# Eight of twelve conditioning blocks moved from TensorE to GpSimd

## What was changed

Blocks 4 to 11 of `w_ada` no longer pass TensorE as blocks. GpSimd loads each in two halves of 1 MB into a slot of its own (slot 3 of the ring, which leaves three for the other weights), multiplies each of its eight parts of 128 x 512 by a column of `cond`, and adds it to a sum of 128 x 512. Each sum has its own place: `gain` for blocks 4 and 5, places of `acc` for 6 to 9, and expert memory for 10 and 11. `gain` is zeroed, and its first row holds the gate part of `b_ada`, so that the sums of 4 and 5 contain it. TensorE keeps the final matmul with ones for each block; those of 4 and 5 come later than before, those of 8 to 11 too. VectorE copies the rows of 4 and 5 where it added them before, and ScalarE no longer copies partial sums. Block 9 begins after the summing matmul of 6, block 10 after `yx`. The bias table of attention, which GpSimd's queue also loads, is issued in the middle of block 4. The first expert weights are loaded after the eighth sum (second half) and after the last use of `wso` 1 (first half).

```diff
 def front_slots():
-    s = [("ada", 0), ("ada", 1), ("top",), ("ada", 2), ("ada", 3), ("bottom",)]
...
+    return {("ada", 0): 2, ("ada", 1): 0, ("top",): 1, ("ada", 2): 3, ("ada", 3): 2, ("bottom",): 0,
+            ("win", 2): 1, ("win", 3): 2, ("wkv",): 0, ("win", 4): 1, ("win", 5): 2,
...
+ADA_SLOT = 3
+ADA_ORDER = (6, 7, 4, 5, 8, 9, 10, 11)
...
+        def load_half(n, half):
+            src = io["w_ada"][ADA_ORDER[n] - 4][:, 2048 * half:2048 * half + 2048]
+            pool.dma_start(ada_w[:, half].rearrange("p k n -> p (k n)"), src).then_inc(ada_half[half], 16)
+
+        def sum_columns(j, between=None):
+            n, out = ADA_ORDER.index(j), ada_sum(j)
+            started = j in (4, 5)
+            for half in range(2):
+                pool.wait_ge(ada_half[half], 16 * (n + 1))
+                for i in range(4):
+                    k = 4 * half + i
+                    w = ada_w[:, half, i]
+                    step(pool.tensor_scalar(w if k or started else out, w, cond[:, k, 0:1], None, ALU.mult))
+                    if k or started:
+                        step(pool.tensor_tensor(out, out, w, ALU.add))
+                    if k == 3 and between:
+                        between()
+                if n + 1 < len(ADA_ORDER):
+                    load_half(n + 1, half)
+            pool.nop().then_inc(acc_ready, 1)
...
+        pool.wait_ge(ada_done, 2)
+        for half in range(2):
+            load_half(0, half)
+        pool.wait_ge(*B.ready("mod", 1))
+        pool.wait_ge(cond_ready, 1)
+        sum_columns(6)
         pool.wait_ge(line_ready, 1)
         pool.dma_start(line_one.rearrange("a (h n) -> (a h) n", h=HEADS), line_sb).then_inc(line_out, 16)
...
+        sum_columns(7, spread_lines)
+        pool.wait_ge(gain_in, 16)
+        sum_columns(4, bias_table)
+        sum_columns(5)
+        sum_columns(8)
+        pool.wait_ge(*B.ready("m", 6))
+        sum_columns(9)
+        pool.wait_ge(*B.ready("yx", 1))
+        sum_columns(10)
+        sum_columns(11)
...
-        def ada(j):
-            w = wait_slot("ada", j)
-            pe.wait_ge(*B.empty("a", j))
-            for k in range(KC):
-                g = k % 4
-                ins = matmul(pe, bank("a", j)[32 * g:32 * g + 32], cond[:, k], w[:, k], k < 4, k >= 4)
-            ins.then_inc(*B.fills("a", j))
...
         def mod_rows(j):
-            pe.wait_ge(ada_in, j - 1)
+            pe.wait_ge(acc_ready, ADA_ORDER.index(j) + 1)
             pe.wait_ge(*B.empty("m", j))
-            matmul(pe, bank("m", j), ones, acc[:, j % 3]).then_inc(*B.fills("m", j))
+            matmul(pe, bank("m", j), ones, ada_sum(j)).then_inc(*B.fills("m", j))
...
-        ada(10)
         gate(1)
+        mod_rows(4)
...
         y_transposes(0)
-        mod_rows(10)
+        mod_rows(5)
         attn_out((2,))
-        ada(11)
...
         x1_transposes(1, 2)
+        mod_rows(10)
         router(1, range(6, KC))
+        mod_rows(11)
...
-                take(TT(v, v, bank("m", j), ALU.add), "m", j)
+                take(dve.tensor_copy(v, bank("m", j)), "m", j)
```

More of the change, by code:

```diff
@@ L135, with __init__ @@
 class Uses:
-    def __init__(self, full, free, names, inc=1, base=None, twice=(), first=0):
+    def __init__(self, full, free, names, inc=1, base=None, twice=(), first=0, places=None):
         n = len(full)
@@ L148, in __init__ @@
             assert name not in self.at, name
-            b = (first + i) % n
+            b = (first + i) % n if places is None else places[name]
             self.at[name] = (b, self.per[b])
@@ L202, in front_banks @@
     u += [("q", t) for t in range(NT)] + [("kv",), ("a", 1), ("qi", 1), ("kw", 0), ("mod", 1), ("qi", 0), ("kw", 1), ("bvec",)]
-    u += [("xbc", 0), ("xbc", 1), ("a", 4), ("kvT",), ("qT", 0), ("qT", 1), ("kiT",), ("m", 4)]
+    u += [("xbc", 0), ("xbc", 1), ("kvT",), ("qT", 0), ("qT", 1), ("kiT",)]
     u += [("kv_up", s, t) for s in range(2) for t in range(NT)]
     u += [("dots", 0, g) for g in range(4)] + [("xbc", 2), ("xbc", 3)]
-    u += [("dots", 1, g) for g in range(4)] + [("a", 5)] + [("kT", t) for t in range(NT)]
@@ L207, in front_banks @@
-    u += [("xbc", 4), ("xbc", 5), ("m", 5)]
-    u += [("S", 0, g) for g in range(4)] + [("z", 0, 0), ("z", 0, 1)] + [("PT", 0, j) for j in range(2)] + [("a", 6)]
+    u += [("dots", 1, g) for g in range(4)] + [("kT", t) for t in range(NT)]
+    u += [("xbc", 4), ("xbc", 5)]
+    u += [("S", 0, g) for g in range(4)] + [("z", 0, 0), ("z", 0, 1)] + [("PT", 0, j) for j in range(2)]
     u += [("O", 0)]
     u += [("S", 1, g) for g in range(4)] + [("ga", 0), ("m", 6), ("ga", 1), ("z", 1, 0), ("z", 1, 1)]
-    u += [("PT", 1, j) for j in range(4)] + [("a", 7)] + [("xT", 0, j) for j in range(2)] + [("O", 1)]
@@ L212, in front_banks @@
-    u += [("xT", 1, j) for j in range(2)] + [("m", 7), ("BT",), ("acum",), ("sums",), ("a", 8)]
-    u += [("cb", c) for c in range(2)] + [("row", 0, j) for j in range(4)] + [("m", 8), ("ga", 2), ("ga", 3)]
+    u += [("PT", 1, j) for j in range(4)] + [("xT", 0, j) for j in range(2)] + [("O", 1)]
+    u += [("xT", 1, j) for j in range(2)] + [("m", 7), ("BT",), ("acum",), ("sums",)]
+    u += [("cb", c) for c in range(2)] + [("row", 0, j) for j in range(4)] + [("ga", 2), ("ga", 3)]
     u += [("state", g) for g in range(SG)]
-    u += [("yi", 0, g) for g in range(SG)] + [("row", 1, j) for j in range(4)] + [("a", 9)]
@@ L216, in front_banks @@
[L216 to L219, removed]
+    u += [("yi", 0, g) for g in range(SG)] + [("row", 1, j) for j in range(4)]
+    u += [("yx", g) for g in range(SG)] + [("ga", 4), ("ga", 5), ("brow",)] + [("yi", 1, g) for g in range(SG)]
@@ L220, in front_banks @@
+    u += [("ga", 6), ("ga", 7), ("m", 4), ("ya", 0), ("ya", 1)] + [("yT", 0, j) for j in range(2)] + [("m", 5)]
+    u += [("ya", 2)] + [("yT", 1, j) for j in range(2)] + [("ya", 3)]
+    u += [("ys", 0), ("m", 8), ("ys", 1), ("ys", 2), ("m", 9), ("ys", 3)]
     u += [("x1", 0, 0), ("x1", 0, 1), ("x1", 1, 0), ("nT", 0, 0), ("nT", 0, 1), ("x1", 1, 1), ("nT", 1, 0), ("x1", 1, 2)]
     u += [("rl", 0), ("rl", 1), ("nT", 1, 1), ("nT", 1, 2)]
-    u += [("cum", t) for t in range(NT)] + [("count",)] + [("hg", j) for j in range(2)]
+    u += [("cum", t) for t in range(NT)] + [("count",), ("m", 10), ("m", 11)] + [("hg", j) for j in range(2)]
@@ L223, in front_banks @@
     return u
 def front_slots():
-    s = [("ada", 0), ("ada", 1), ("top",), ("ada", 2), ("ada", 3), ("bottom",)]
[L229 to L233, removed]
+    return {("ada", 0): 2, ("ada", 1): 0, ("top",): 1, ("ada", 2): 3, ("ada", 3): 2, ("bottom",): 0,
+            ("win", 2): 1, ("win", 3): 2, ("wkv",): 0, ("win", 4): 1, ("win", 5): 2,
+            ("win", 6): 0, ("gate", 0): 1, ("win", 7): 2, ("gate", 1): 0, ("gate", 2): 1, ("gate", 3): 2,
+            ("wo",): 0, ("wso", 0): 1, ("wso", 1): 2, ("wout", 0): 0, ("wout", 1): 1}
@@ L237 @@
+FIRST_PAIR_BANK = len(front_banks()) % BANKS
+ADA_SLOT = 3
+ADA_ORDER = (6, 7, 4, 5, 8, 9, 10, 11)
 WIN_LAST = [("q", 1), ("qi", 0), ("kw", 1), ("xbc", 1), ("xbc", 3), ("xbc", 5), ("z", 0, 1), ("z", 1, 1)]
@@ L418, in __init__ @@
         self.slot_full = self.slots_filled = None
+        self.pool_steps = self.act_steps = self.dve_steps = None
         self.staged_in = ctx.enter_context(nc.semaphore("staged_in"))
@@ L511, in load_by_halves, with load_first @@
         sp.dma_start(dst[:, SLOT:], src[:, SLOT:]).then_inc(self.rest(name), 16)
+    def load_first(self, sp, io, S, used, part):
+        name, cols = ("gu", 0, 0), slice(part * SLOT, (part + 1) * SLOT)
+        sp.wait_ge(*used)
+        sp.dma_start(self.mem.place(S.no(name))[:, cols], self.source(io, name, 0)[:, cols])\
+          .then_inc(*((self.second_in[0], 16) if part else S.fills(*name)))
     def load_when_free(self, sp, io, S, name, used):
@@ L518, in load_when_free @@
         sp.wait_ge(*used[1])
-        sp.dma_start(dst[:, SLOT:], src[:, SLOT:]).then_inc(self.second_in[name[2] // (QUARTERS - 1)], 16)
-        if name[2] == QUARTERS - 1:
-            sp.nop().then_inc(self.rest(name), 16)
+        sp.dma_start(dst[:, SLOT:], src[:, SLOT:]).then_inc(self.second_in[1], 16)
+        sp.nop().then_inc(self.rest(name), 16)
     def load_weights(self, sp, io, S, B, pair, it, skip=0, last=False):
@@ L843, in first_block @@
     B = Uses(bank_full, bank_free, front_banks())
-    S = Uses(slot_full, slot_full, front_slots(), inc=16)
-    BP = Uses(bank_full, bank_free, PAIR_BANKS, base=B.after(), first=1)
+    S = Uses(slot_full, slot_full, front_slots(), inc=16, places=front_slots())
+    BP = Uses(bank_full, bank_free, PAIR_BANKS, base=B.after(), first=FIRST_PAIR_BANK)
     SP = Uses(place_full, place_full, PAIR_SLOTS, inc=16, first=1)
@@ L854, in first_block @@
     tables_in = sem("tables_in")
-    act_step, dve_step = sem("act_step"), sem("dve_step")
+    act_step, dve_step, pool_step = sem("act_step"), sem("dve_step"), sem("pool_step")
     cond_ready = sem("cond_ready")
@@ L874, in first_block @@
```

(141 more changed lines are left out.)

## The program it belongs to

```python
cond = jax.nn.silu(c)
mod = cond @ w_ada[l] + b_ada[l]
sh_m, sc_m, g_m, sh_f, sc_f, g_f = jnp.split(mod[:, None, :], 6, axis=-1)
h = _rms(x, norm_mix[l]) * (1.0 + sc_m) + sh_m
...
x = x + g_m * (mixed @ w_out[l])
h = _rms(x, norm_ffn[l]) * (1.0 + sc_f) + sh_f
x = x + g_f * _moe(h, w_router[l], b_router[l], w_gu[l], b_gu[l], w_dn[l], b_dn[l])
```

## Where the time went without the edit

| what | value |
|---|---|
| time, median of 3 runs | 2022.99 us (2022.2 to 2023.86) |
| the profiled execution | 2021.93 us, span 2020.1 us |
| TensorE (PE) busy over the span | 1944.1 us (96%) |
| VectorE (DVE) busy | 658.2 us (33%) |
| ScalarE (ACT) busy | 406.6 us (20%) |
| GpSimd (POOL) busy | 65.0 us (3%) |
| 100 to 180 us: PE / DVE / ACT / POOL busy | 79.3 / 69.3 / 28.8 / 0.9 us |
| 180 to 320 us: PE / DVE / ACT / POOL busy | 139.8 / 51.4 / 36.5 / 2.9 us |

### One profiled run, no edit

The page is one execution under the profiler, slowest core; times in us unless marked ns, Lnnn a source line. Parts: engine busy times, 40 slices in busy tenths (PEclk is TensorE's granted clock), DMA queues, the critical chain, the costliest instruction groups (busy, mean ns, idle before and its releaser), DMA issues.

```text
span 2020.1 us, 22280 instructions
## 1 busy us (share of the span) xinstructions
PE 1944.1 (96%) x8948; PEld 1107.0 (55%) x8948; DVE 658.2 (33%) x1358; ACT 406.6 (20%) x861; POOL 65.0 (3%) x93
## 2 busy tenths in 40 slices
PE   7999999999989999999989999999999999999998
PEld 3767886333333333333333333766888456778863
DVE  1487513122122122121212222552333435433353
ACT  2134213111110111111101112253211033422110
POOL 0000000000000000000000000110011011001100
PEclk9999999999999999999999999999999999999999
DMA  9754358999999999999999999263543434335440
GB/s 374 271 211 185 133 213 338 417 432 431 431 434 430 433 431 431 434 430 433 431 431 434 430 428 413 74 231 104 168 151 141 167 114 169 123 125 167 139 171 24
DMA packets 93287, 582.19 MB, mean 288 GB/s; under 512 B 4312, under 2 KB 49504, under 8 KB 75680
## 3 DMA queue, kind: packets, MB, share of 16 engines
q1 hardware_dynamic: 91552, 574.65, 70.2%
q0 software_dynamic: 1664, 6.56, 1.0%
HBM read 580.13 MB, written 2.63 MB: 288 GB/s over the span
## 4 chain that ended last, share of the span: by engine, by line
PE 75%; DMA 20%; DVE 3%; ACT 1%; issue 0%; SPq 0%; DVEq 0%; ACTq 0%
PE psum L385 51%; PE psum L730 11%; DMA ring<-w_gu 9%; PE psum L663 9%; DMA work<-w_gu 9%; DMA ring<-w_dn 2%; PE psum L2270 1%; DVE work L1911 1%; PE psum L717 1%; PE psum L701 1%; DMA ring<-w_ada_first 1%; PE psum L1128 0%; PE psum L1170 0%; PE psum L1159 0%; PE psum L619 0%
## 5 line engine op out<-in xcount | busy, mean ns | idle before, releaser
L385 PE MATMUL psum<-normed,ring 128*128 128x256 f32 (+1 forms) x2400 | 498.8, 369 | 0.1
L385 PEld LDWEIGHTS psum<-normed,ring 128*128 128x128 f32 x2400 | 435.6, 191 | 59.2 <-issue 4.4
L663 PE MATMUL psum<-work,normed 128*64 128x512 f32 x1024 | 233.1, 609 | 25.4 <-DMA work<-w_gu 25.4
L663 PE MATMUL psum<-ring,normed 128*64 128x512 f32 x1024 | 234.8, 613 | 23.0 <-DMA ring<-w_gu 22.4
L385 PE MATMUL psum<-work 128*128 128x128 f32 (+7 forms) x1216 | 222.5, 353 | 0.2 <-ACT work L1492 0.2
L385 PE MATMUL psum<-ring,work 128*128 128x512 f32 (+1 forms) x464 | 197.5, 578 | 0.1
L385 PEld LDWEIGHTS psum<-work 128*128 128x128 f32 (+2 forms) x1216 | 147.7, 185 | 84.5 <-issue 73.5
L663 PEld LDWEIGHTS psum<-work,normed 128*64 128x64 f32 x1024 | 77.7, 140 | 178.7 <-issue 176.6
L663 PEld LDWEIGHTS psum<-ring,normed 128*64 128x64 f32 x1024 | 75.3, 141 | 179.6 <-issue 160.9
L385 PE MATMUL psum<-ring,normed 128*128 128x512 f32 (+1 forms) x368 | 152.1, 567 | 0.7 <-PE psum L385 0.4
L385 PEld LDWEIGHTS psum<-ring,work 128*128 128x128 f32 x464 | 87.4, 190 | 100.0 <-issue 98.7
(11 more groups left out here) (339 smaller groups left out, 1377.3 us busy)
## 6 DMA issues: line engine op xcount, KB each, us to landing
work<-w_gu SPq DMA_DIRECT2D x31, 4096.0 KB, 29.8
ring<-w_gu SPq DMA_DIRECT2D x29, 4096.0 KB, 30.0
work<-w_dn SPq DMA_DIRECT2D x15, 4096.0 KB, 30.1
ring<-w_dn SPq DMA_DIRECT2D x14, 4096.0 KB, 30.1
ring<-w_in SPq DMA_DIRECT2D x23, 2048.0 KB, 9.2
ring<-w_up SPq DMA_DIRECT2D x44, 1024.0 KB, 7.1
ring<-w_down SPq DMA_DIRECT2D x10, 2048.0 KB, 7.8
ring<-w_ada SPq DMA_DIRECT2D x8, 2048.0 KB, 8.9
```

What stands on the lines that cost most here:

```text
L385: return pe.matmul(out, lhsT, rhs, start=first, stop=last, **kw)
L663: ins = pe.matmul(b[r], self.hgT[:, 2 * q + k, r], w[:, 2 * k + e, n0:n0 + 512], start=q == 0 and k == 0, stop=q == QUARTERS - 1 and k == ...
```

## Measured

The edit cost 0.62% of the run time.

The changed kernel takes 2034.52 us (median of 6 runs, 2030.67 to 2036.1) against 2021.5 us before (6 runs): a ratio of 1.0062, 95% interval 1.0049 to 1.0074. It is 0.6% slower; 2013.5 us was forecast, and the outcome lies near the 2037 us of the rival.

A forecast was written before the change was run, and what follows sets the result against it. The prediction took TensorE as pacing the first 340 us, except a VectorE chain from 127 to 181 us; 3.9 + 0.7 + 7.7 - 3 = 9.3 us gained gave 2013.5 us, range 2008 to 2036.

The forecast's parts named there:

- the rival: In the VectorE chain, GpSimd's reads block some 25 two-input operations, adding 24 us and ending at 2037 us; slower 0.40.
- the sum: Over the stretches before the experts: 3.9 + 0.7 + 7.7 - 3 = 9.3 us gained.
- GpSimd's time: GpSimd's products estimated at 0.65 us each, about 17 us a block with the steps, 136 us in all.
- Blocks 4 and 5: Ahead of the VectorE chain, taking these blocks off TensorE lets the chain start earlier, 3.9 us.
- The 7.7 us: In TensorE's own stretch from 186 us, the gain from removing blocks 8 to 11.
- The 3 us: Added cost in TensorE's last stretch: summing matmuls of blocks 4 and 5 move there, those of 10 and 11 behind x1.

## Looking back

### Why the prediction was wrong

**The main cause.** GpSimd's arithmetic slowed VectorE just where VectorE sets the pace. With the 128 products and sums left out and all else of the change kept, the kernel took 2006.81 us in place of 2034.52; with the same arithmetic added to the kernel before, on spare memory, 2038.34 in place of 2020.79. In the trace of the changed kernel VectorE's chain of selection, softmax and convolution taps takes 104.4 us, without the arithmetic 83.0 us. TensorE waits for it, 13.8 and 9.9 us at the longest.

**The balance.** In the traces, by the start of the experts' matmuls, the arithmetic costs 25.0 us (354.64 against 329.64): 1.5 us before the chain begins, 21.4 us in it, and 2.1 us behind. The rest of the change gains 15.6 us (345.27 against 329.64). The difference is the 9.4 us lost. By the medians it is 27.7 us of cost, 14.0 to 14.7 of gain and 13.0 of loss.

**The step that failed** was to leave the meeting of VectorE and GpSimd out of the sum and to hold it only as the rival, because no row of the kernel before showed the two engines in such operations at one time. The sum gave the change 9.3 us of gain and the meeting no cost. The rival had some 25 VectorE operations wait for one of GpSimd, 24 us, and ended at 2037 us. Measured were 21.4 us in the chain, of which 12.7 us are in the 12 groups of convolution taps (a tensor_scalar and three taps each): the first six groups took 12.0 us before (137.90 to 149.93) and take 18.4 us now (144.08 to 162.45), and the other six the same. In most groups the tensor_scalar takes 0.25 us longer and one of the three taps 0.88 us. That 2037 us came so near is partly luck. From the softmax's logits on, where the prediction counted its waits, the chain grew by 14.6 us (65.0 against 50.4 without the arithmetic). The other 6.8 us lie ahead of them, in a stretch where TensorE had set the pace before; and the 2013.5 us to which the 24 were added were 6.7 too many.

**GpSimd's time was put too low.** A product of 128 x 512 was estimated at 0.65 us from a memset; it takes 1.56 us undisturbed, more than a sum at 1.27. A block takes 23.5 us (45.02 to 68.5) and not 17. So GpSimd was at work almost without a break from 45 to 212 us and covered the whole chain, and GpSimd was held up as well: a product at 165.34 us, while VectorE added two tensors for 2.29 us, took 3.69. The sums were still in time: the last was done at 285 us, and its matmul stands behind 340 us. Lateness was never the trouble.

**What the forecast had right, and too low.** The forecast gave the change 9.3 us; without the arithmetic the kernel gained 14.0 us (2020.79 to 2006.81). Blocks 4 and 5 were to let the VectorE chain start 3.9 us earlier; without the arithmetic it started 2.2 us earlier. But behind the chain TensorE's stretch up to the experts shrank from 163.0 us (182.28 to 345.27) to 150.2 (179.49 to 329.64), 12.8 us, where the sum had 4.7 (7.7 for blocks 8 to 11, less 3 for summing matmuls that moved). The 7.7 us were sized right. (A block is eight matmuls with two records each, and each group of 32 rows sums two k; the section on the kernel before says 16 and four. The 1.93 us a block are taken from the records and hold.) The 3 us were too many: as many summing matmuls left the long part of this stretch as came to it, and with those that came to its end the part ahead of the gathering of the experts' tokens grew from 13.0 to 14.0 us (322.98 to 335.98, and 310.52 to 324.52). Much of the rest goes with TensorE's clock: before, 0.93 of it was granted in 180 to 205 us and 0.92 in 320 to 340 us, and the matmuls that gather the first experts' tokens took 2.89 and 3.73 us; without the arithmetic they took 1.88 and 2.12, and the clock was 1.00 from 180 to 205 us. Why it did not fall there is not shown.

**What the forecast did not have: the clock.** TensorE's waits are followed by a lower granted clock. Three stretches of the changed kernel (start and end, length, busy us of PE, PEld, DVE, ACT, POOL, then the granted clock):

```profile
160.00:180.00 20.00, 20.00 (x74) 13.28 (x73) 17.54 (x14) 8.65 (x8) 18.84 (x12) 1.00 0.46 183
180.00:200.00 20.00, 6.19 (x29) 3.95 (x28) 18.18 (x26) 3.17 (x8) 18.52 (x14) 0.72 0.41 157
200.00:220.00 20.00, 18.76 (x148) 16.88 (x147) 10.12 (x22) 7.96 (x17) 12.22 (x9) 0.85 0.32 106
```

The wait of 13.8 us ends at 199.2 us. Behind it 32 matmul records of attention take 3.63 us, at a granted clock of 0.54 (202.3 to 206.1 us), where they take 1.99 us at full clock. These 1.6 us are most of the 2.1 us lost behind the chain: TensorE went on at 1.2 GHz up to 206.1 us and then at 2.4 (1.00).

**The other candidates.** The loads of 16 MB from GpSimd's queue, the ring of three slots and the new places of the final matmuls are all in the run of 2006.81 us, so they cost nothing that shows. That it takes work of GpSimd that reads to hold up operations with two SBUF inputs is borne out by the kernel before with memsets in place of the added arithmetic, 168.5 us of them: three taps kept their 1.53 us, though tensor_scalars from SBUF to SBUF went from 0.41 to 0.76. That the cost lies in the chain, and not in GpSimd's work as such, is shown by a trace alone: with the sums of the blocks that fell on 102 to 212 us left out and the others kept, the experts begin at 331.26 us, against 329.64 with none and 354.64 with all. That kernel's whole time cannot be used, as its routing went through the experts four times.

### What to carry to other kernels

Before work goes to an idle GpSimd, look at what VectorE does in that stretch: if it is on the chain and its operations read two SBUF operands or go from SBUF to SBUF, they can wait for GpSimd's, and 25.0 us of cost stood here against 15.6 us of gain. An engine's low busy share is no free room while its work slows the engine that sets the pace. Put such work where another engine paces (half of the arithmetic, kept off VectorE's chain, cost 1.6 us), or let VectorE's operand stay in PSUM (such operations kept their 1.80 us). Adding the arithmetic alone to the old kernel, on spare memory, shows the danger in one run before the rest is built; its price there, 17.6 us, was less than the 27.7 us in the change itself (TensorE's two long waits for VectorE were 10.7 and 2.9 us there, and 13.8 and 9.9 in the change).

### What the runs showed that was not expected

On GpSimd a tensor_scalar of 128 x 512 in float32 takes 1.56 us, longer than a tensor_tensor of the same shape with two inputs (1.27), and three times a memset (0.53). A product is also no closed door: the tap at 144.78 us ran its usual 0.50 us inside the span of a product from 143.54 to 145.47, the one at 145.30 began in it and took 0.50 us too, and the tap that met the sum waited. GpSimd's spans in the profile are rough, so where in a product the access is held is open.

Memsets, which read nothing, slowed the kernel before by 8.6 us in the median (2029.4 against 2020.79). The one execution with a trace, 2025.72 us, shows how 4.1 us of it came about: VectorE's SBUF-to-SBUF tensor_scalar took 0.76 us in place of 0.41, and its chain grew from 83.6 to 89.1 us. The rest is not shown.
